# A trunk layer on eight cores: the opening in four stages, its first 96 matmuls in one block, one tree of branches moved and reordered

## The chip, the cores and the metric

One program runs on the 8 cores of one Trainium2 chip. The metric is the device time in microseconds of the slowest core. Each core loads its role (0 to 7) and runs the program of that role.

## The reference, cut to what matters

One layer for 4096 prompt rows and 64 sample rows of 1024 features, float32:

```python
mod = jax.nn.silu(c) @ w_ada + b_ada                     # c: one vector each for prompt and sample
shift, scale, gate = jnp.split(mod[:, None, :], 3, axis=-1)
h = _rmsnorm(x, norm_g) * (1.0 + scale) + shift
z = h @ w_in       # rq, rk, rv, rg (512 each), aq (512), ak, av (128 each), ag (512)
# retention over rq, rk, rv with a running state; windowed attention with sinks over aq, ak, av
y = jnp.concatenate([r_out * silu(rg), a_out * silu(ag)], axis=-1) @ w_out
x = x + gate * y                                          # then a last rmsnorm
```

## The kernel before, in words

**Tiles.** The prompt is cut into 32 tiles of 128 rows, the sample is one more. `OWN` gives each core its run of tiles (7, 6, 5, 4, 3, 3, 2, 2, core 0 also the sample). The retention state needs all earlier keys and values, so a core first computes rk and rv of every tile ahead of its own (its prefix: none on core 0, 25 tiles on core 5, 30 on core 7) and adds them up in one PSUM bank (`U`). For its own tiles it runs nine blocks of weights (`BLOCKS`: rk, rv, kv, aq, rq, rg, ag, o0, o1) in groups of up to three tiles.

**A dense product** (`D`, its second half `E`) is h of one tile by one block of weights, 128x1024 by 1024x512, in split precision: h and the weights each have a rounded part (`hh`, `wh`, cast by ScalarE) and a remainder (`hl`, `wl`, a subtraction on VectorE). Three passes of 8 matmuls (hh wh, hh wl, hl wh) make 24. The result lies in one of two banks, `z_bank`, and is evicted by ScalarE or VectorE; rk and rq are rotated by VectorE (three operations), from where `kT` transposes them.

**Preparing h.** `S` squares a tile's rows (ScalarE) and takes the power (GpSimd); `V` spreads the factor by a matmul and VectorE multiplies the transposed x; `P` applies shift and scale in eight instructions and casts; `L` is the remainder.

**Opening.** Eight pieces `A0` to `A7` of the modulation's weights, 1 MiB each and 128 input features by the 2048 columns of shift and scale, are multiplied with silu(c) into one bank as they land. Only with the last one is the sum whole; `M` copies it, transposes it and adds the biases. The first two blocks of weights (rk, rv) are loaded behind the eight pieces, 1 MiB a half, cast by `W` in quarters, remainders in `Wl`. Tiles 0 and 1 share `P` between ScalarE and VectorE (`SHARED_H`).

**Order.** `Plan._deal` deals all steps of a core into one list; every engine walks the list in order and does its part of each step, so an instruction that waits holds all that is behind it on its engine. SP issues all DMAs, in the list's order. A weight block's successor is loaded into the one staging buffer when its remainder is taken. `T` and `G` are late tables and the gate's modulation, from `background()`.

**Eight programs.** `on_each_core` (before: called first thing by every engine, after the loads that all share) reads the role and goes down a binary tree of `If`/`Else` to one of eight straight programs, in the order 0 to 7 in memory: core 0 never jumps, core 7 jumps three times, and all but the last jump past the others at their end. SP's last wait, for the stores of y, is inside its program.

Of the kernel before, what the change touches and what calls it, by code (L numbers as in the profile page):

```python
# [24 lines left out]
P = 128  # L25
# [19 lines left out]

OWN = [7, 6, 5, 4, 3, 3, 2, 2]
# [10 lines left out]
ADA_PIECES, GATE_PIECES = KC, KC // 2  # L57
# [5 lines left out]
SHARED_H = 2  # L63

LATE_LOADS = 1 + 1 + 1


class Plan:
# [3 lines left out]
    TURNED = ("G", "kT", "qT", "rT", "akT", "aqT", "pT", "pv", "aT", "V")  # L72
# [51 lines left out]
    def _deal(self):  # L124
# [6 lines left out]

        prepare = [x for m in range(M) for x in (("V", m), ("P", m), ("L", m), ("S", m + 2)) if x[1] < M]
# [68 lines left out]
        def background():  # L201
# [13 lines left out]
        def dense(block, key, weight, ends_block=False, ends_h=False):  # L215
# [5 lines left out]
            if block in ("o0", "o1"):  # L221
                need(("rT", key[1]), ("aT", key[1]))
            else:
                while ("L", self.h_of(key)) not in self.nth:
                    go_on_preparing()
# [4 lines left out]
            for step in between.get(nth_dense, ()):  # L230
                put(*step)
# [16 lines left out]
            if nth_dense:  # L248
                background()
            if key[0] == "pre":  # L250
                if block == "rv":
                    after(2, "U", key[1])
# [12 lines left out]

        for kind, i in (("A", 0), ("A", 1), ("A", 2), ("A", 3), ("S", 0), ("A", 4), ("V", 0), ("A", 5), ("A", 6), ("A", 7), ("M", 0),
                        ("W", 0), ("W", 1), ("P", 0), ("Wl", 0), ("Wl", 1), ("W", 2), ("W", 3), ("L", 0), ("Wl", 2), ("Wl", 3)):
            put(kind, i)
        between = {0: (("S", 1), ("V", 1), ("W", 4), ("W", 5), ("P", 1), ("Wl", 4), ("Wl", 5), ("W", 6), ("W", 7), ("S", 2),
                       ("Wl", 6), ("Wl", 7), ("L", 1)), 1: (("V", 2),)}  # L270
        prepare = [x for m in range(2, M) for x in (("V", m), ("P", m), ("L", m), ("S", m + 2)) if x[1] < M]
        prepare[0:4] = [("S", 3), ("P", 2), ("L", 2), ("S", 4)]
# [23 lines left out]

    def _number(self):
# [17 lines left out]
def build_program(nc, inputs, outputs, scratch):  # L315
    (x_rows, x_cols, mod_cols, w_ada, w_blocks, w_kv, state_ret, cache_kt, cache_k, cache_v, sink, final_g,
# [6 lines left out]
    with ctx:  # L323
# [34 lines left out]
        aq_t = sb("aq_t", [P, 2, 4, P])  # L358
        gates = sb("gates", [P, GATES, COLS])
        late_rows = sb("late_rows", [P, 2 * D])  # L360
        out_gate, fin_g = late_rows[:, 0:D], late_rows[:, D:2 * D]
        second_row = out_gate[:, :]
# [14 lines left out]
        def piece(n):  # L377
# [3 lines left out]
        neg_half, norm_eps, gn_eps = piece(4), piece(1), piece(4)  # L381
        ssq, mean_sq, rstd = piece(2), piece(2), piece(2)
        cols = piece(2 * KC + 3 * KC + KC)
        c_in = cols[:, 0:2 * KC].rearrange("p (c k) -> p k c", c=2)
        b_col = cols[:, 2 * KC:5 * KC]
        g_col = cols[:, 5 * KC:6 * KC]
        c_th = piece(2 * KC).rearrange("p (k c) -> p k c", c=2)
# [12 lines left out]
        ada_buffers = [ret[:, i].rearrange("p a n -> p (a n)") for i in range(GROUP)]  # L400
        ada_buffers += [h_place[:, low, 2:4].rearrange("p m n -> p (m n)") for low in range(2)]
        ada_buffers += [rx[:, 0:2].rearrange("p s a n -> p (s a n)"), p_sb[:, :, :].rearrange("p h n -> p (h n)"),
                        p_t[:, :, :, :].rearrange("p h k n -> p (h k n)")]
# [5 lines left out]
        mod_b, turned_b = qs_b, upd_b  # L409
# [5 lines left out]
        wide_set, old_loaded, fin_g_loaded, ada_used, mod_rows_out, mod_turned, mod_set, sink_set = (sem(n) for n in (  # L415
            "wide_set", "old_loaded", "fin_g_loaded", "ada_used", "mod_rows_out", "mod_turned", "mod_set", "sink_set"))
# [4 lines left out]
        stage_loaded, direct_loaded = ([sem(f"{n}{i}_loaded") for i in range(2)] for n in ("stage", "direct"))  # L421
        w_hi, w_lo = sem("w_hi"), sem("w_lo")

        second_row_loaded, row_loaded, ssq_done, mean_done, rstd_done, rstd_spread = (sem(n) for n in (
            "second_row_loaded", "row_loaded", "ssq_done", "mean_done", "rstd_done", "rstd_spread"))
        xt_loaded = [sem(f"xt{i}_loaded") for i in range(2)]
        rope_loaded = [sem(f"rope{i}_loaded") for i in range(H_RING)]
        h_done, h_hi, h_lo, late_half_done, late_half_hi = (sem(n) for n in ("h_done", "h_hi", "h_lo", "late_half_done", "late_half_hi"))
# [21 lines left out]
        x_added, f_sq, f_eps, f_mean_done, f_rstd_done, fin_done, y_stored, last_scaled, last_first_half = (sem(n) for n in (  # L450
            "x_added", "f_sq", "f_eps", "f_mean_done", "f_rstd_done", "fin_done", "y_stored", "last_scaled", "last_first_half"))
# [7 lines left out]
        def on_each_core(eng, program):  # L459

            core = eng.value_load(role[0:1, 0:1], min_val=0, max_val=CORES - 1)

            def among(first, past):
                if past - first == 1:
                    program(plans[first])
                    return
                middle = (first + past) // 2
                with eng.If(core < middle):
# [21 lines left out]
        def half_loaded(q):  # L490

            if q // 2 == 1:
                return direct_loaded[q % 2], 16
            return stage_loaded[q % 2], 16 * max(q // 2, 1)
# [942 lines left out]
```

## Time and profile before

| | us |
|---|---|
| median of 3 runs | 567.61 |
| lowest, highest | 566.18, 567.69 |
| the profiled execution | 566.17 |
| its span, slowest core (0) | 564.4 |
| spans of cores 1 to 7 | 520.5, 539.6, 541.7, 516.2, 554.6, 529.3, 557.9 |

On core 0 TensorE is busy for 513.3 us (91% of the span), VectorE 337.2, ScalarE 233.8. The page's chain of waits gives TensorE 75%, DMA 7%, ScalarE 6%. The median time from issue to landing of a 1 MiB weight half is 5.1 us. A time in the profile counts from the span's start.

### The profile page before, as it was taken

The page shows a single profiled execution, that of the slowest core. Times are in us where ns is not written, and L with a number is a line of the kernel's source. Part 1 is how long each engine was busy: PE and PEld are TensorE (multiplying, and loading weights), DVE is VectorE, ACT ScalarE, POOL GpSimd, SP SyncE. Part 2 cuts the span into 40 slices and gives each one's busy share as a digit, 9 for nine tenths or more (in the row PEclk, how much of TensorE's full clock was granted, in tenths as well). Part 3 has the DMA queues.
Part 4 walks back from the last instruction along what each step waited for, and adds up shares of the span by engine and source line. Part 5 has one row for each costly group of instructions (what it writes and reads, how often), then busy time and mean ns, then how long its engine had stood idle before and what let it go on. Part 6 is the DMA issues. An engine that isn't in the chain of part 4 may idle for free.

```text
span 564.4 us, 7642 instructions; the slowest of 8 cores (516.2 to 564.4 us)
## 1 busy us (share of the span) xinstructions
PE 513.3 (91%) x2820; PEld 419.2 (74%) x2820; DVE 337.2 (60%) x543; ACT 233.8 (41%) x465; POOL 32.1 (6%) x68
## 2 busy tenths in 40 slices
PE   1648988899999989999999999999999999799992
PEld 0015866777888868888897788887888887688882
DVE  0038455356686767766344677776666556777862
ACT  1036553427343459441153734345343253654411
POOL 1002100000000110010000000001001000000200
PEclk9968899799999999999999999999999999999998
DMA  7997379752422254453434122225344664324321
GB/s 214 343 341 257 109 257 296 258 226 80 161 75 77 74 172 170 154 199 111 150 144 155 56 93 77 94 73 159 119 141 151 194 228 161 132 93 150 111 113 25
DMA packets 21453, 87.39 MB, mean 155 GB/s; under 512 B 2296, under 2 KB 8448, under 8 KB 14240
## 3 DMA queue, kind: packets, MB, share of 16 engines
q1 hardware_dynamic: 21408, 86.82, 45.5%
q8 instruction: 25, 0.41, 0.3%
q14 instruction: 20, 0.16, 0.1%
HBM read 82.54 MB, written 4.33 MB: 154 GB/s over the span
## 4 chain that ended last, share of the span: by engine, by line
PE 75%; DMA 7%; ACT 6%; DVE 4%; issue 4%; POOL 2%; SPq 1%; DVEq 0%; ACTq 0%; POOLq 0%
PE bank L1227 29%; PE bank L1217 27%; DMA stage<-in_w_blocks 7%; PE bank L1161 5%; PE bank L1343 5%; PE bank L1326 3%; ACT x_t L795 2%; PE bank L1276 1%; PE bank L1287 1%; ACT p_sb L853 1%; PE bank L1288 1%; ACT wh L807 1%; PE bank L1263 1%; SPq L578 1%; PE bank L1236 1%
## 5 line engine op out<-in xcount | busy, mean ns | idle before, releaser
L961 DVE TENSOR_TENSOR wl<-stage,wh 128x1024 fp32r<-128x1024 f32 (+1 forms) x104 | 117.9, 1158 | 51.3 <-ACT wh L807 51.3
L807 ACT ACTIVATE wh<-stage 128x1024 fp32r<-128x1024 f32 (+1 forms) x104 | 100.2, 1003 | 68.3 <-DMA stage<-in_w_blocks 41.7
L1217 PE MATMUL bank<-wh,hh 128*128 128x512 f32 (+1 forms) x448 | 110.5, 389 | 5.3 <-ACT hh L801 3.6
L1227 PE MATMUL bank<-wh,hl 128*128 128x512 f32 (+1 forms) x448 | 106.3, 380 | 0.0
L1217 PEld LDWEIGHTS bank<-wh,hh 128*128 128x128 f32 x448 | 78.7, 191 | 23.7 <-issue 4.2
L1227 PEld LDWEIGHTS bank<-wh,hl 128*128 128x128 f32 x448 | 82.1, 193 | 16.3
L1227 PE MATMUL bank<-wl,hh 128*128 128x512 f32 (+1 forms) x224 | 61.5, 397 | 0.0
L1217 PE MATMUL bank<-wl,hh 128*128 128x512 f32 (+1 forms) x224 | 57.6, 379 | 0.0
L853 ACT ACTIVATE p_sb<-p_sb,small 128x256 f32<-128x256 f32 x64 | 31.6, 496 | 43.8 <-DVE small L1099 43.8
L1217 PEld LDWEIGHTS bank<-wl,hh 128*128 128x128 f32 x224 | 41.0, 191 | 8.1
L1227 PEld LDWEIGHTS bank<-wl,hh 128*128 128x128 f32 x224 | 38.5, 192 | 6.1 <-issue 0.7
L1217 PE MATMUL bank<-wh,y_t 128*128 128x512 f32 x128 | 32.2, 394 | 0.0
L1227 PE MATMUL bank<-wh,y_t 128*128 128x512 f32 x128 | 31.7, 390 | 0.0
L1087 DVE TENSOR_TENSOR p_sb<-bank,mask 128x512 f32<-128x512 f32 x32 | 19.9, 683 | 16.7 <-PE bank L1326 15.9
L1343 PEld LDWEIGHTS bank<-av_row,p_t 128*128 128x128 f32 x240 | 28.5, 192 | 0.5
L1343 PE MATMUL bank<-av_row,p_t 128*128 128x64 f32 x240 | 28.8, 273 | 0.0
L1227 PEld LDWEIGHTS bank<-wh,y_t 128*128 128x128 f32 x128 | 24.0, 188 | 5.2
L1217 PEld LDWEIGHTS bank<-wh,y_t 128*128 128x128 f32 x128 | 23.7, 188 | 4.8
L924 DVE TENSOR_TENSOR x_t<-x_t,bank 128x1024 f32<-128x1024 f32 x8 | 9.7, 1216 | 26.9 <-PE bank L1183 26.9
L832 ACT ACTIVATE gates<-bank 128x512 f32<-128x512 f32 x16 | 9.5, 595 | 38.3 <-PE bank L1227 34.7
L878 ACT ACTIVATE q_row<-rx 128x512 f32<-128x512 f32 x16 | 10.1, 631 | 34.5 <-DVE rx L1008 30.7
L795 ACT ACTIVATE x_t<-x_t,small 128x128 f32<-128x128 f32 x56 | 22.4, 484 | 4.1 <-DVE x_t L924 4.1
(125 smaller groups left out, 602.5 us busy)
## 6 DMA issues: line engine op xcount, KB each, us to landing
stage<-in_w_blocks SPq DMA_DIRECT2D x46, 1024.0 KB, 5.1
x_t<-in_x_cols SPq DMA_DIRECT2D x8, 512.0 KB, 4.2
late_rows<-in_w_ada SPq DMA_DIRECT2D x4, 1024.0 KB, 8.2
rx<-in_x_rows SPq DMA_DIRECT2D x8, 512.0 KB, 5.2
x_row<-in_x_rows SPq DMA_DIRECT2D x7, 512.0 KB, 4.9
out_y_own<-rx SPq DMA_DIRECT2D x7, 512.0 KB, 4.4
ret<-in_w_ada SPq DMA_DIRECT2D x3, 1024.0 KB, 12.6
stage<-in_w_kv SPq DMA_DIRECT2D x6, 512.0 KB, 4.5
```

The lines of the kernel that those rows point to most:

```text
L795: last = A(x_t[:, m % 2, k], x_t[:, m % 2, k], ACT.Identity, bias=h_shift[:, k, c:c + 1], scale=h_scale[:, k, c:c + 1])
L807: A(weight_quarter(wh, q), raw_quarter(q), ACT.Copy).then_inc(w_hi, 1)
L853: last = A(p_sb[:, h], p_sb[:, h], ACT.Exp, bias=s_bias[:, h:h + 1], scale=SCORE_SCALE, accum_out=p_sum[:, h:h + 1])
L878: A(q_row[:, :], rx[:, slot, half], ACT.Square, scale=D ** -0.5, accum_out=f_ssq[:, slot, half:half + 1]).then_inc(f_sq, 1)
L924: V.tensor_tensor(x_t[:, m % 2], x_t[:, m % 2], tr_of(plan, kind, key)[:, 0:P].unsqueeze(1).to_broadcast([P, KC, P]), ALU.mult).then_inc(t ...
L961: V.tensor_tensor(weight_quarter(wl, key), raw_quarter(key), weight_quarter(wh, key).bitcast(F32), ALU.subtract).then_inc(w_lo, 1)
L1087: last = V.tensor_tensor(p_sb[:, 2 * b:2 * b + 2], s_banks[b][:, :].rearrange("p (h k) -> p h k", h=2), mask[:, :].unsqueeze(1).to_broadca ...
L1161: last = nc.tensor.transpose(out[:, c * P:(c + 1) * P], rows[:, c * P:(c + 1) * P], ident[:, :])
L1217: mm(z_bank[d % 2][:, 0:n], a, b, start=i == 0, stop=False)
L1227: last = mm(z_bank[d % 2][:, 0:n], a, b, start=False, stop=i == half - 1)
L1326: last = mm(s_banks[2 * g + j // 2][:, c:c + n_cols], aq_t[rows, key % 2, j, :], keys[rows, :], start=True, stop=True, tile_position=(g * ...
L1343: last = mm(out[:, c:c + HD], p_t[:, h, part, :], values[:, g * HD:(g + 1) * HD], start=part == 0, stop=part == 1)
```

## The change

- **Modulation by columns.** `w_mod` is laid out so that two pieces (`A` 2s and 2s+1) hold all input features for 256 shift and 256 scale columns, which feed two of the eight feature chunks: stage s. Each stage has its own `MR` (copy), `MS` (four small matmuls with a 2-column matrix `fold` in place of transposes, biases), `H` (m, s) for tiles m = 0 (VectorE) and 1, 2 (ScalarE), and `HL`.
- **Loads.** Order: x of tiles 0 and 1, six pieces, quarters 0 and 1 of both first blocks (0.5 MiB each, straight by quarter), x of tile 2, the last two pieces, the other quarters, rows and x of tile 3, angles, the kv halves, x of tiles 4 and 5.
- **Row sums.** Tiles 0 to 2 get their sum of squares from the transposed x by matmuls with a column of ones (`Q`), not from rows.
- **The block of 96.** `D0` (s, m) does the three passes of stage s of tile m for both rk and rv: 12 matmuls; eight of them fill four banks with the first four products. The evictions `E` of these four come after.
- **Branches.** The whole opening is shared by all cores and lies ahead of the tree; the leaves lie in the order `LEAVES`, so cores 0, 7, 5 have 0, 1 and 1 jumps, core 4 three. SP waits for the last store behind the tree.
- **Background.** Preparation steps after the first products are redealt (`{1: 2, 2: 0, 3: 2, 4: 0, 6: 0}`), `T` has two steps rather than three, the gate's steps come two products later, `U` of the first two tiles too.

```diff
+FIRST = 3
+STAGES = 4
+FIRST_PRODUCTS = 4
+LEAVES = [0, 7, 5, 2, 3, 6, 1, 4]
...
+        prepare = [("V", 3), ("P", 3), ("S", 4), ("L", 3), ("V", 4), ("P", 4), ("S", 5), ("L", 4), ("S", 6)]
+        gate[0:0] = [None, None]
...
-            for _ in range(4):
+            for _ in range({1: 2, 2: 0, 3: 2, 4: 0, 6: 0}.get(nth_dense, 4)):
...
-                    after(2, "U", key[1])
+                    after(5 if nth_dense < FIRST_PRODUCTS else 2, "U", key[1])
...
+    def _open(self):
+        put(("Q", 0), ("Q", 1), ("V", 0), ("V", 1))
+        for s in range(3):
+            put(("A", 2 * s), ("A", 2 * s + 1), ("MR", s), ("MS", s), ("H", 0, s), ("H", 1, s), ("HL", 1, s))
+        put(("W", 0), ("W", 4), ("Wl", 0), ("Wl", 4), ("D0", 0, 0), ("W", 1), ("W", 5), ("Wl", 1), ("Wl", 5), ("D0", 0, 1), ("D0", 1, 0))
+        put(("Q", 2), ("D0", 1, 1), ("W", 2), ("W", 6), ("Wl", 2), ("A", 6), ("A", 7), ("MR", 3), ("Wl", 6), ("V", 2), ("D0", 2, 0))
+        put(("W", 3), ("W", 7), ("MS", 3), ("H", 0, 3), ("H", 1, 3), ("Wl", 3), ("Wl", 7), ("HL", 1, 3), ("D0", 2, 1))
+        put(("D0", 3, 0), ("D0", 3, 1), ("S", 3))
+        for s in range(STAGES):
+            put(("H", 2, s), ("HL", 2, s))
+        self.shared = len(self.steps)
...
-                    program(plans[first])
+                    program(plans[LEAVES[first]])
...
+                sp.wait_ge(ssq_done, 4)
+                sp.dma_start(x_row[:, :], x_rows[plan.tile_of_h(4)]).then_inc(row_loaded, 16)
...
-                            sp.wait_ge(ssq_done, 2)
+                            sp.wait_ge(first_lo[2], STAGES)
                             sp.dma_start(gate_sum[:, :], gate_bias_tab).then_inc(gate_bias_loaded, 16)
                             load_gate_piece(0)
...
-                sp.wait_ge(y_stored, 16 * (plan.n + 1))
+                sp.wait_ge(y_stored, 16 * (plan.n - 1))
...
+            on_each_core(sp, role_of(sp), program)
+            sp.wait_ge(last_stored, 2 * 16)
...
+                    elif kind == "D0":
+                        s, m = key
+                        pe.wait_ge(first_hi[m], s + 1)
+                        for some in ("hi hi", "lo hi", "hi lo"):
+                            if some == "lo hi":
+                                pe.wait_ge(first_lo[m], s + 1)
+                            a, b = (hl if some == "lo hi" else hh), (wl if some == "hi lo" else wh)
+                            for w in range(2):
+                                pe.wait_ge(w_lo if some == "hi lo" else w_hi, weights_through(STAGES * w + s))
+                                for k in range(2 * s, 2 * s + 2):
+                                    last = mm(first_banks[2 * m + w][:, :], a[:, m, k], b[:, w, k], start=k == 0 and some == "hi hi",
+                                              stop=k == KC - 1 and some == "hi lo")
+                                if s == STAGES - 1 and some == "hi lo":
+                                    last.then_inc(dense_done, 1)
...
-                        by_quarters = w < 2 and plan.first_dense_of_weight[w] == key
+                        by_quarters = w == 2 and not plan.prefix and plan.first_dense_of_weight[w] == key
...
-            on_each_core(pe, program)
+            place = role_of(pe)
+            steps_of(plans[0], plans[0].steps[:plans[0].shared])
+            on_each_core(pe, place, program)
```

## Rows read from the trace of the kernel before

**Rows 1.** The cores: microseconds from first to last instruction, mean granted TensorE clock

```profile
core 0: 564.4 us, clock 0.974
...
core 5: 554.6 us, clock 0.978
...
core 7: 557.9 us, clock 0.986
```

**Rows 2.** TensorE's timeline, core 0, opening: start, duration, instructions [idle before <- releaser]

```profile
12.65 1.94 PE L1171 MATMUL bank<-ret,gates 128*32 128x512 f32 x8 [12.65 <-DMA ret<-in_w_ada]
...
34.61 1.93 PE L1171 MATMUL bank<-p_t,gates 128*32 128x512 f32 x8 [2.07 <-DMA p_t<-in_w_ada]
...
42.05 3.78 PE L1217 MATMUL bank<-wh,hh 128*128 128x512 f32 x8 [3.58 <-ACT hh L801]
...
68.54 2.09 PE L1217 MATMUL bank<-wh,hh 128*128 128x512 f32 x8
...
74.11 0.60 PE L1161 MATMUL bank<-ident,ret 128*128 128x128 f32 x4
...
74.69 0.48 PE L1217 MATMUL bank<-wh,hh 128*128 128x512 f32 x1
```

**Rows 3.** Stretches of core 0: busy time of each engine, granted clock, DMA share, GB/s

```profile
40.00:50.00 10.00, 7.95 (x25) 6.42 (x26) 8.47 (x12) 7.72 (x14) 1.72 (x2) 0.63 0.98 332
...
100.00:110.00 10.00, 9.64 (x62) 7.89 (x63) 2.82 (x4) 3.60 (x11) 0.00 (x0) 0.73 0.87 311
```

**Rows 4.** TensorE's timeline, core 7, opening

```profile
27.06 4.07 PE L1171 MATMUL bank<-ret,gates 128*32 128x512 f32 x22 [27.06 <-issue]
...
76.49 2.09 PE L1217 MATMUL bank<-wh,hh 128*128 128x512 f32 x8
```

**Rows 5.** SP's DMA issues, core 7, around the tree of branches

```profile
26.35 3.29 SPq L718 DMA_DIRECT2D vdec<-in_vdec_tab  x1
...
52.12 0.34 SPq L611 DMA_DIRECT2D x_row<-in_x_rows  x1
```

**Rows 6.** ScalarE's timeline, core 0, opening

```profile
37.79 2.00 ACT L807 ACTIVATE wh<-stage 128x1024 fp32r<-128x1024 f32 x2 [27.57 <-DMA stage<-in_w_blocks]
...
39.70 1.63 ACT L795 ACTIVATE x_t<-x_t,small 128x128 f32<-128x128 f32 x4
...
41.37 0.63 ACT L801 ACTIVATE hh<-x_t 128x512 fp32r<-128x512 f32 x1
...
43.80 1.04 ACT L785 ACTIVATE late_rows<-late_rows 128x1024 f32<-128x1024 f32 x1
```

**Rows 7.** VectorE's timeline, core 0, opening

```profile
44.04 2.35 DVE L961 TENSOR_TENSOR wl<-stage,wh 128x1024 fp32r<-128x1024 f32 x2
...
56.28 0.68 DVE L910 TENSOR_TENSOR swap<-bank,rope 128x512 f32<-128x512 f32 x1
...
58.28 1.21 DVE L924 TENSOR_TENSOR x_t<-x_t,bank 128x1024 f32<-128x1024 f32 x1
...
69.23 0.88 DVE L1027 SCALAR_TENSOR_TENSOR st<-st,bank 128x128 f32<-128x128 f32 x4
```

**Rows 8.** Timeline of all engines, core 0, around the aq weights

```profile
98.83 1.06 ACT L807 ACTIVATE wh<-stage 128x1024 fp32r<-128x1024 f32 x1 [2.44 <-DMA stage<-in_w_blocks]
...
100.36 0.45 PE L1161 MATMUL bank<-ident,ak_row 128*128 128x128 f32 x1 [3.85 <-ACT av_row L821]
```

**Rows 9.** TensorE's waits, core 0: waiter <- releaser: us in total, times, longest

```profile
PE bank L1263 <- DVE ret L1018: 2.2, 1, 2.2
```

**Rows 10.** The chain of waits, core 0: start, duration, what

```profile
91.58 7.22 DMA stage<-in_w_blocks
...
551.67 2.73 PE bank L1227 x12
```

**Rows 11.** SP's last DMA issues, core 0 and core 7

```profile
558.95 0.60 SPq L694 DMA_DIRECT2D out_y_sample<-rx  x1
...
555.11 0.43 SPq L694 DMA_DIRECT2D out_y_own<-rx  x1
```

More of the change, by code:

```diff
@@ L223, in dense @@
             else:
-                while ("L", self.h_of(key)) not in self.nth:
+                while self.h_of(key) >= FIRST and ("L", self.h_of(key)) not in self.nth:
                     go_on_preparing()
@@ L264, in dense @@
                 after(1, "fin", own)
[L266 to L272, printed above, removed]
+        self._open()
         for i in range(self.prefix):
@@ L295, in _deal, with put @@
         assert not prepare
+    def _open(self):
+        def put(*steps):
+            for kind, *key in steps:
+                self._put(kind, key[0] if len(key) == 1 else tuple(key))
+        put(("Q", 0), ("Q", 1), ("V", 0), ("V", 1))
[8 more added lines that the diff above has]
+        self.shared = len(self.steps)
     def _number(self):
@@ L457, in wait, with role_of, on_each_core @@
                 eng.wait_ge(s, value)
-        def on_each_core(eng, program):
-            core = eng.value_load(role[0:1, 0:1], min_val=0, max_val=CORES - 1)
+        def role_of(eng):
+            return eng.value_load(role[0:1, 0:1], min_val=0, max_val=CORES - 1)
+        def on_each_core(eng, place, program):
             def among(first, past):
                 if past - first == 1:
-                    program(plans[first])
+                    program(plans[LEAVES[first]])
                     return
                 middle = (first + past) // 2
-                with eng.If(core < middle):
+                with eng.If(place < middle):
                     among(first, middle)
@@ L765, in _ @@
             g.memset(norm_eps, NORM_EPS)
+            g.memset(ones, 1.0).then_inc(ones_set, 1)
             g.memset(gn_eps, GN_EPS)
-            on_each_core(pool, program)
+            place = role_of(pool)
+            steps_of(plans[0], plans[0].steps[:plans[0].shared])
+            on_each_core(pool, place, program)
         @block.scalar
@@ L887, in _ @@
             A(c_th, c_in, ACT.Tanh, scale=0.5).then_inc(c_tanh, 1)
-            on_each_core(act, program)
+            place = role_of(act)
+            steps_of(plans[0], plans[0].steps[:plans[0].shared])
+            on_each_core(act, place, program)
         @block.vector
@@ L917, in rotate @@
                     seen["rotation"] += 1
[L919 to L920 removed]
+                for kind, key in steps:
+                    if kind == "Q":
                         m = key
[L922 removed]
+                        dve.wait_ge(ssq_summed, m + 1)
+                        wait(dve, rstd_done, m - 1)
+                        V.tensor_scalar(mean_sq[:, m % 2:m % 2 + 1], tr_of(plan, kind, key)[:, 0:1], NORM_EPS, None, ALU.add
+                                        ).then_inc(tr_emptied[plan.turn[kind, key] % 2], 1)
+                    elif kind == "V":
+                        m = key
+                        dve.wait_ge(*x_loaded(m))
+                        if m < FIRST:
+                            dve.wait_ge(ssq_done, m + 1)
@@ L1139, in _ @@
             V.tensor_scalar(c_wide[:, :, 0:2], c_silu, 0.5, None, ALU.mult).then_inc(c_ready, 1)
-            on_each_core(dve, program)
+            place = role_of(dve)
+            steps_of(plans[0], plans[0].steps[:plans[0].shared])
+            on_each_core(dve, place, program)
         @block.tensor
@@ L1162, in turn_rows @@
                     return last
-                for kind, key in plan.steps:
-                    if kind == "A":
-                        r = key
-                        if r == 0:
+                for kind, key in steps:
+                    if kind == "Q":
+                        out = tr_bank_free(kind, key)
+                        if key == 0:
+                            pe.wait_ge(ones_set, 1)
+                        pe.wait_ge(ssq_done, key + 1)
+                        for k in range(KC):
+                            last = mm(out[:, 0:1], squares[:, k], ones[:, 0:1], start=k == 0, stop=k == KC - 1)
+                        last.then_inc(ssq_summed, 1)
+                    elif kind == "A":
+                        s, part = divmod(key, 2)
+                        if key == 0:
@@ L1428 @@
     shared = {"in_" + n: v for n, v in laid.items()}
-    maps = [dict(shared, in_role=np.array([[core]], np.int32)) for core in range(CORES)]
+    maps = [dict(shared, in_role=np.array([[LEAVES.index(core)]], np.int32)) for core in range(CORES)]
     got = run_bass_kernel_spmd(nc, maps, core_ids=list(range(CORES))).results
```

328 lines of the change are left out of this document (198 added, 130 removed).

## The prediction

> **What bounds the kernel now.** I read the spans of the cores first [rows 1]: core 0 is the last to end, at 564.4 us, core 7 ends 6.5 and core 5 9.8 us before it. So core 0 sets the time until it gains 6.5 us more than core 7. Then TensorE's timeline of core 0 [rows 2], because the page gives PE 91% of the span: what is not product is the opening. Eight pieces of modulation land one after another, the first at 12.65 and the last at 34.61 us, which is 3.14 us for a MiB, and the first dense product starts at 42.05. After that the engine still does not run freely: the fourth product ends at 74.11 and the fifth (rk of tile 2) starts at 74.69, where four products of 24 matmuls, 5.57 us each by the pair 68.54 and 74.11, would take 22.3; they took 32.1. Of this distance the reader sees two causes: the first eight matmuls take 3.78 us, where eight take 2.09 later, and the granted clock is 0.63 in that stretch [rows 3], a mix of the levels 1.2 and 2.4 GHz after an engine that had mostly waited; and the weights of the second product land late.
>
> Core 7 has another opening [rows 4]: its first modulation matmul runs at 27.06, and not a DMA released it but "issue". Core 0 takes no jump in the tree of `If`s around the eight programs, core 7 takes three. SP of core 7 shows the same [rows 5]: its last shared DMA is issued by 29.64, the first behind the tree at 52.12, 22.5 us for three jumps, 7.5 each, with all DMA engines full. At the end of the program [rows 11], the time from the start of the last store's issue to the end of the span is 5.4 us on core 0, but 2.8 on core 7, whose program lies last and has nothing to jump over. So a jump in quiet costs about 2.6 us.
>
> **The opening, step by step (core 0).** *Landing.* The changed order puts x of tiles 0 and 1 (1 MiB) and six pieces (6 MiB) ahead, as many bytes as lay ahead of the sixth piece before. Its place is 12.65 + 5 x 3.14 = 28.4 us. Its four matmuls take 1.9, the copy `MR` 0.7, four small ones and the three small VectorE operations of `MS` about 1.5 (before, with full transposes, ScalarE began to scale at 39.70 [rows 6], 3.2 after the last piece's matmuls): shift and scale of stage 2 stand at 32.5. ScalarE, in order, scales tile 1's stage (two of 0.41 and a copy of 0.4, from [rows 6]) and casts two weight quarters at 0.95 each; these landed at 30 and 31.5. TensorE can start at 34.8 instead of 42.05, 7.2 us earlier.
>
> *Products.* 96 matmuls at 0.227 (twelve take 2.73, [rows 10]) are 21.8. The engine comes out of waits as before, so I charge the same slow start: 12 matmuls lose 2.7. Between the parts lie work that had been hidden or had lain earlier: sums `Q2` 1.3, `A6` and `A7` 2.1, `V2` and `MS3` 0.9. Sum 28.8: the 96 matmuls end at 63.6. No wait is added, since what each part needs is there: W2, W6, W3, W7 land between 44 and 49 (11.6 to 13.6 MiB by 3.14), pieces 6 and 7 by 42.4. VectorE has its own chain behind `A7` (two low parts of 1.2 each, the multiplication of tile 2 of 1.2, `MS3`, stage 3 of tile 0, two low parts, tile 1: [rows 7]) and ends about 59.8, one us ahead of the last low-part matmuls. Before, four products ended at 74.11.
>
> *Handover.* The real price comes here. The rotation of product 0 had run beside product 1; now the four evictions stand in line behind the 96. ScalarE ends shared work at about 63.5: `MS3` is done at 56, then tile 1's stage 1.3, the square of tile 3 1.2 [rows 6], tile 2 in four stages of 1.25. VectorE follows with the last low part at 64.1. Then on core 0, from [rows 7]: rotation 2.0 (three operations), `VD0` 0.7 (one of that width), x of tile 3 1.2, the state update 0.9, the second rotation 2.0, the key transpose on TensorE 0.6. In all 7.4 with handshakes: rk of tile 2 starts at 71.6, against 74.69. TensorE has 2.4 us of small work in these 8 us. So of 10.5 us gained at the end of the four products 3.1 are left.
>
> *Behind it.* A pause of this size brings the slow start again (the wait of 3.85 at 100.36 was followed by a clock of 0.73, [rows 3, 8]): -2.6. On the other side the 2.2 us for which an update waited for `VD` [rows 9] go away, as ScalarE has that eviction done 2 us ahead. At the end of rk of tile 2 core 0 is 2.7 ahead.
>
> *The next weights.* [rows 8] show ScalarE's queue held by the cast of the aq half: the cast waited for its load until 98.83, and the chain of waits gives that load 7.22 us [rows 10], because gate piece, tables and x shared the engines; behind that cast stand the kv evictions, and TensorE waits 3.85 for them. The change issues `T0` and `T1` right behind the handover, at 64 to 66: 2.3 MiB, through by 74. The aq halves then land in about the page's median of 5.1. Of the wait 1.8 us go, 2.4 stay, and of the 2.1 lost to the slow clock behind it (0.27 of the 8 us with products) one goes too: +2.8 together.
>
> *The end.* SP waits for the last store behind the jump instead of ahead of it. The write (about 2.3) and the jump (2.6) then overlap: +2.1 on core 0.
>
> **Sum, core 0**: 2.7 + 2.8 + 2.1 = 7.6, and 0.4 for kv's by-quarter waits, 8.0: span 556.4. The profiled execution took 566.17 for a span of 564.4, 1.8 around it, and the median of the three runs is 1.4 above that: 556.4 + 3.2 = 559.6.
>
> **Core 7.** The branch now lies at 64, when one MiB at most is in flight, and the new order of leaves leaves one jump. It costs between 2.6 [rows 11] and 7.5 [rows 5]; I take 3, as the traffic is nearer to that of the end. Its fifth product needs just two of the three operations of one rotation: 64.1 + 3 + 1.4 = 68.5 against 76.49 [rows 4], 8.0 less 0.9 for the moved `U0` and 2.6 for the slow start: 4.5, and I allow up to 3 more, should its later waits for gate pieces shrink as core 0's aq wait [rows 8]. Span 550.4 to 553.4, below core 0. Core 5 gains as much and the end's 2.1 besides. The jump would have to cost more than 6 to put core 7 last.
>
> The Trainium skill (Runtime: NRT & Kernel Launch, Instruction fetch mechanics) says that a taken branch outside the two pages held forces a DMA for the target; this trace agrees, with 14.4 us between core 0's and core 7's first matmul. Its page DMA: Bandwidth & Descriptors (Queues, rings and completion order) says that an engine alternates between queues packet by packet, by which a fetch would hardly notice a full queue and core 7 would come out as with a jump of 2.6; the trace does not bear that out, a jump took 7.5 there.
>
> **Rivals.** (a) *The handover is cheap*: the clock stays at its upper level through the pause, and the aq halves land in 3.6. For it: small matmuls do run in the pause. Core 0 gains 2.6 + 1 + 1.5 more, span 551.3, and core 7 at 551 to 553 is as late: 554.5 to 556. (b) *The jump in the middle is dear*: all engines jump at once while SP's queue fills. At 7.5 for each, core 7 gains nothing (8.0 - 4.5 - 0.9 - 2.6), ends at 557.9 and is last: 561 to 562. With the opening itself 2 us later on all cores, 563.5. (c) *Slower*: interleaved stages and two banks in turn keep the TensorE clock at 1.2 GHz through all 96 matmuls. The remaining 84 would lose 0.227 each, 19 us, and core 0 would end 11 us later than now, at 578. It decides from 35 slow matmuls beyond the twelve. Against it: the engine is fed without a gap, and before it rose after 12 matmuls even so. (d) *Nothing gained*: the evictions, the jump and the aq wait give all back, 566 to 569; this needs 8 us that I have not found.
>
> **Numbers.** Forecast (557 to 561.5, core 0 last) 0.47; (a) 0.22; (b) 0.17; (c) 0.06; (d) 0.08, of which half lies within 0.3% (565.9 to 569.3, about what a measurement of this kernel can tell from no change) and half just below. Faster 0.47 + 0.22 + 0.17 + 0.04 = 0.90, same 0.04, slower 0.06. Unknown costs: the slow start 0 to 5.3 in two places, the jump 2.6 to 7.5, the aq landing 3.6 to 7.3. Range: 553.5 to 564.
>
> **What would show it.** Right: first dense matmul near 35 on every core, the 96 in one block to 63.6, then some 8 us on core 0 with only transposes and an update, 4 to 5 us on core 7; the first matmuls of each block at about 0.47; gate piece and tables issued before 70; core 0's last store within 3.5 us of its end. Wrong: a dense start past 38 (a landing behind), waits for `wl` inside the block (VectorE's chain), a jump over 6 us (issue ahead of VectorE's rotation), or core 7 last.

## The result and the profile after

The changed kernel takes **591.1 us** (median of 4 runs, 587.4 to 591.3) against 567.7 for the kernel before in the same call: ratio 1.038, interval 1.033 to 1.044. Times are medians of all runs; ratios leave out the runs in which some of the cores ran at a lowered clock, or which were over 1.5% longer than the fastest of their kernel. I had forecast 559.6 and "faster" with a chance of 0.9. The forecast is wrong, and of the wrong sign.

The spans of the cores in the profile after, the first thing to look at:

```profile
core 0: 585.6 us, clock 0.954
...
core 5: 557.5 us, clock 0.988
...
core 7: 556.5 us, clock 0.981
```

Beside [rows 1] core 7 gained 1.4 us, core 5 lost 3, and core 0 lost 21.2 and is alone at the end. The other five cores lost 4.5 to 13.3 us, but end at 546.2 or earlier. So what sets the time happened on core 0. TensorE's waits on core 0 (line, releaser: total, times, longest) name it:

```profile
PE bank L1281 <- ACT late_rows L858: 11.8, 2, 10.6
PE bank L1374 <- DMA late_rows<-in_w_gate: 8.3, 1, 8.3
PE bank L1402 <- ACT ret L900: 6.3, 1, 6.3
PE bank L1271 <- DVE ret L1008: 5.1, 2, 3.1
...
PE bank L1485 <- DVE y_t L1179: 1.9, 1, 1.9
```

To read the place of each loss I set the start of every dense product of core 0 against the same product before. After minus before: fifth product +7.9, ninth (kv of tile 2) +1.1, tenth (aq of tile 0) **+11.3**, between 10.9 and 12.5 until the 22nd (+11.3 there), then **+21.1** from the 25th on, constant again but for 1.5 at the end; the stretch behind the last product is 1.3 shorter. So there are three steps, and little is lost in between.

**First step: the handover.** TensorE of core 0, to be held against [rows 2]:

```profile
10.56 3.54 PE L1281 MATMUL bank<-small,late_rows 128*128 128x1 f32 x16 [10.56 <-ACT late_rows L858]
15.32 3.58 PE L1281 MATMUL bank<-small,late_rows 128*128 128x1 f32 x16 [1.21 <-ACT late_rows L858]
...
20.56 3.20 PE L1291 MATMUL bank<-h_place,gates 128*32 128x512 f32 x16
...
37.58 2.08 PE L1313 MATMUL bank<-wh,hh 128*128 128x512 f32 x4 [2.92 <-ACT wh L893]
...
66.52 1.07 PE L1313 MATMUL bank<-wl,hh 128*128 128x512 f32 x4
69.61 0.63 PE L1271 MATMUL bank<-ident,ret 128*128 128x128 f32 x4 [2.03 <-DVE ret L1008]
...
76.73 2.05 PE L1402 MATMUL bank<-ret 128*128 128x128 f32 x8 [6.26 <-ACT ret L900]
81.83 1.09 PE L1271 MATMUL bank<-ident,ret 128*128 128x128 f32 x4 [3.06 <-DVE ret L1008]
82.57 3.04 PE L1355 MATMUL bank<-wh,hh 128*128 128x512 f32 x8
```

The dense start is at 37.58 and the block of 96 ends at 67.6; it has no wait in it. Then come 15.0 us in which TensorE does four small things. The longest wait is the first state update's, 6.26 us for line 900, an eviction. ScalarE in that stretch:

```profile
66.92 0.58 ACT L900 ACTIVATE ret<-bank 128x512 f32<-128x512 f32 x1
70.28 0.60 ACT L922 ACTIVATE ret<-bank 128x512 f32<-128x512 f32 x1 [2.78 <-PE bank L1271]
71.83 3.18 ACT L881 ACTIVATE aq_t<-aq_t,small 128x128 f32<-128x128 f32 x8 [0.95 <-DVE aq_t L1024]
75.04 1.06 ACT L887 ACTIVATE hh<-aq_t 128x1024 fp32r<-128x1024 f32 x1
76.00 0.58 ACT L900 ACTIVATE ret<-bank 128x512 f32<-128x512 f32 x1
```

The reader is to see the order: the second value eviction (rv of tile 1, at 76.00) had its data since 67.6, but stands behind the whole of `P3`. And the update needs just that eviction, because its bank `upd_b` is now also the bank of the fourth product: the diff has `pe.wait_ge(z_emptied[1], 2)` in `upd`.

**Second step: the gate piece.** TensorE ahead of the tenth product, and SP (three issues in the first row, two in the second):

```profile
117.76 1.94 PE L1374 MATMUL bank<-late_rows,gates 128*32 128x256 f32 x16 [8.34 <-DMA late_rows<-in_w_gate]
119.62 3.29 PE L1355 MATMUL bank<-wh,hh 128*128 128x512 f32 x8
```

```profile
97.98 9.14 SPq L639 DMA_DIRECT2D stage<-in_w_blocks  x3
107.17 12.95 SPq L628 DMA_DIRECT2D late_rows<-in_w_gate  x2
```

With two `None` ahead of the gate's steps, G0 comes behind W15 (the last quarter of the aq weights) in the list. SP therefore issues the next gate piece only when the tenth weight half has found its buffer free, at 106.80, and the piece follows at 107.17; it lands 10.45 us later (the chain of waits), and G1 stands ahead of a product. Behind the wait eight matmuls take 3.29 us instead of 1.98.

**Third step: a row of x.** ScalarE and TensorE at the first output products (o0):

```profile
224.88 1.06 ACT L874 ACTIVATE x_row<-x_row 128x1024 f32<-128x1024 f32 x1 [3.27 <-DMA x_row<-in_x_rows]
225.84 0.18 ACT L874 ACTIVATION_READ_ACCUMULATOR x_row<-x_row 128x1 f32 x1
225.93 0.58 ACT L918 ACTIVATE gates<-bank 128x512 f32<-128x512 f32 x1
```

```profile
227.89 7.02 PE L1485 MATMUL bank<-av_row,p_t 128*128 128x64 f32 x32 [1.91 <-DVE y_t L1179]
```

S5 had been put behind P4 in the list of preparation. P4 is held back until its h buffer is free, so S5 and S6 come close one behind the other, and as S6 waits for its row, the eviction of the gates (line 918) and all that depends on it stands behind it in ScalarE's queue. The 32 short matmuls behind the wait take 7.02 us, twice their usual 3.52 (the chain of waits).

Core 7, to be held against [rows 4]:

```profile
65.07 1.07 PE L1313 MATMUL bank<-wl,hh 128*128 128x512 f32 x4
70.87 0.46 PE L1323 MATMUL bank<-ident,small 128*128 128x128 f32 x2 [4.73 <-issue]
71.86 3.41 PE L1355 MATMUL bank<-wh,hh 128*128 128x512 f32 x8 [0.53 <-DVE ret L1004]
```

Its fifth product starts 4.6 us earlier than before, and its one jump shows as "issue" 4.73, idle time in which the engine waited for nothing that the profile shows.

### The profile page after: what moved, and what is told of

The parts are those of the page before. It is cut to its first block, busy times and chain, and to the rows that moved or that the text cites. A ratio compares the mean times of both kernels' runs of the same rounds, so it can differ in the third digit from the quotient of the medians.

```text
span 585.6 us, 7859 instructions; the slowest of 8 cores (529.5 to 585.6 us)
## 1 busy us (share of the span) xinstructions
PE 528.3 (90%) x2896; PEld 438.2 (75%) x2896; DVE 342.6 (59%) x567; ACT 235.4 (40%) x467; POOL 30.9 (5%) x66
## 4 chain that ended last, share of the span: by engine, by line
PE 78%; ACT 6%; DVE 6%; DMA 4%; issue 3%; ACTq 1%; POOL 1%; DVEq 0%; SPq 0%; POOLq 0%
PE bank L1365 27%; PE bank L1355 26%; PE bank L1485 5%; PE bank L1271 5%; PE bank L1313 3%; PE bank L1468 3%; DMA late_rows<-in_w_gate 2%; PE bank L1281 2%; PE bank L1291 1%; PE bank L1415 1%; PE bank L1402 1%; PE bank L1427 1%; ACT p_sb L940 1%; PE bank L1428 1%; ACTq L482 1%
## 5 line engine op out<-in xcount | busy, mean ns | idle before, releaser
L893 ACT ACTIVATE wh<-stage 128x1024 fp32r<-128x1024 f32 (+1 forms) x104 | 100.3, 1003 | 44.1 <-PE bank L1365 25.7
L1355 PE MATMUL bank<-wh,hh 128*128 128x512 f32 (+1 forms) x416 | 103.5, 392 | 0.3 <-ACT wh L893 0.3
L1365 PE MATMUL bank<-wh,hl 128*128 128x512 f32 (+1 forms) x416 | 96.4, 374 | 0.0
L1355 PEld LDWEIGHTS bank<-wh,hh 128*128 128x128 f32 x416 | 74.6, 195 | 16.9 <-issue 3.4
L1365 PEld LDWEIGHTS bank<-wh,hl 128*128 128x128 f32 x416 | 74.3, 188 | 14.5
L1365 PE MATMUL bank<-wl,hh 128*128 128x512 f32 (+1 forms) x208 | 55.9, 391 | 0.0
L1355 PE MATMUL bank<-wl,hh 128*128 128x512 f32 (+1 forms) x208 | 52.7, 375 | 0.0
L1355 PEld LDWEIGHTS bank<-wl,hh 128*128 128x128 f32 x208 | 37.8, 190 | 7.4
L1365 PEld LDWEIGHTS bank<-wl,hh 128*128 128x128 f32 x208 | 35.2, 189 | 5.7 <-issue 0.7
L1485 PE MATMUL bank<-av_row,p_t 128*128 128x64 f32 x240 | 32.2, 293 | 1.9 <-DVE y_t L1179 1.9
L1485 PEld LDWEIGHTS bank<-av_row,p_t 128*128 128x128 f32 x240 | 31.6, 210 | 2.8 <-DVE y_t L1179 2.3
L949 ACT ACTIVATE p_t<-bank 128x512 f32<-128x512 f32 x16 | 9.6, 597 | 33.0 <-PE bank L1271 33.0
L817 POOL TENSOR_TENSOR small<-gn_mv,small 128x4 f32<-128x4 f32 x8 | 3.2, 402 | 343.3 <-DVE gn_mv L1155 343.3
```

The costliest lines, as they stand in the source:

```text
L893: A(weight_quarter(wh, q), raw_quarter(q), ACT.Copy).then_inc(w_hi, 1)
L1355: mm(z_bank[d % 2][:, 0:n], a, b, start=i == 0, stop=False)
L1365: last = mm(z_bank[d % 2][:, 0:n], a, b, start=False, stop=i == half - 1)
L1485: last = mm(out[:, c:c + HD], p_t[:, h, part, :], values[:, g * HD:(g + 1) * HD], start=part == 0, stop=part == 1)
```

## The experiments

Each kernel differs from the changed one by what its diff shows; e4 to e10 build on each other, as said. Product times are core 0's.

**e1, the first value eviction no longer behind P3.**

```diff
-            for _ in range({1: 2, 2: 0, 3: 2, 4: 0, 6: 0}.get(nth_dense, 4)):
+            for _ in range({1: 0, 2: 0, 3: 4, 4: 0, 6: 0}.get(nth_dense, 4)):
```

> The changed kernel with one edit: behind the second product (rv of tile 0 to rv of tile 1 on core 0) no background step is placed, and four instead of two behind the fourth, so that ScalarE's eviction of rv of tile 1, for which the first state update waits, no longer stands behind V3 and P3. Theory (the orders of steps cost the time, each by its own wait): the wait of 6.3 us ahead of the first update goes, P3 then lies behind the rk of tile 2, and that product starts at 77.4 instead of 82.57; core 0 and the time fall by 5, to 586 of 591. Rival (what costs is the block and its handover as such: slow clock, branch, evictions in line; a wait that is moved comes back as another): rk of tile 2 stays at 81 to 83, and the time at 590 to 592.

Measured: 584.9 us, ratio to before 1.030 (1.023 to 1.036). The update's wait fell to 1.27 us, and the pause behind the block from 15.0 to 10.2. The fifth product started at 79.69, not 77.4; 1.4 of that is this profile's later dense start. The wait was P3's, and at this place the rival (waits merely move) is refuted. That the time follows is not shown by this run alone: its interval overlaps that of the changed kernel (1.033 to 1.044), and in its profile, of the longest of the four runs, the gain on core 0 is lost again by the end (the last product starts 1.2 us later than in the changed kernel).

**e2, the gate one step earlier.**

```diff
-        gate[0:0] = [None, None]
+        gate[0:0] = [None]
```

> The changed kernel with one edit: one None instead of two ahead of the gate's steps, so G0 lies ahead of the ninth half of weights in SP's order as in the kernel before. Theory: the wait of 8.34 us of TensorE for the gate piece at the ninth product goes, and with it the clock that falls behind it; the ninth and tenth products of core 0 stay +1 against before instead of +11.3; time 581 of 591. Rival: the gate piece is late because the transfers in that stretch are more than the queues carry, then the wait for it becomes one for the aq half of about the same size, 588 to 591.

Measured: 583.9 us, ratio 1.032 (1.024 to 1.039). Between ninth and tenth product 0.4 us were lost instead of 10.2; SP issued that gate piece at 101.29, and TensorE no longer waits for it. But the ninth product now stands at +8.6, not +1.1. An aq half takes 6.48 us to land (the chain of waits) against 5.17 in the changed kernel, ScalarE waits for it ahead of the kv evictions, and TensorE waits for these 2.79 us against 1.51:

```profile
100.92 6.48 DMA stage<-in_w_blocks
```

```profile
108.96 0.45 PE L1271 MATMUL bank<-ident,ak_row 128*128 128x128 f32 x1 [2.79 <-ACT av_row L907]
```

So the rival is right in part: a wait for the aq half came, but a smaller one. From the fifth to the tenth product the changed kernel loses 3.4 us (+7.9 to +11.3) and this one gains 1.8 (+10.8 to +9.0): the gate's place is worth 5.2 us on core 0 by these two profiles, half of the step of 10.2. What makes the aq half late stays open, as in e3, with the gate in its late place, it takes 6.47 too. The time's interval overlaps that of the changed kernel.

**e3, S5 ahead of the blocked P4.**

```diff
-        prepare = [("V", 3), ("P", 3), ("S", 4), ("L", 3), ("V", 4), ("P", 4), ("S", 5), ("L", 4), ("S", 6)]
+        prepare = [("V", 3), ("P", 3), ("S", 4), ("L", 3), ("V", 4), ("S", 5), ("P", 4), ("L", 4), ("S", 6)]
```

> The changed kernel with one edit: in the list of preparation S5 stands ahead of P4 instead of behind it, so that it doesn't stay behind the blocked P4 until the ag product. Theory: ScalarE no longer stands 3.27 us for a row of x ahead of the sample's gates, TensorE's pv isn't held, the step from +11.3 to +21.1 between products 21 and 24 of core 0 falls to about 1 to 2, time 582 of 591. Rival: the step comes from the clock alone (pv at its lower level because of the wait ahead), and the gates come late for another reason: 588 to 591.

Measured: 582.2 us, ratio 1.027 (1.020 to 1.034). From the 14th product to the 27th the distance to before is +13.5 without change: the third step is gone. The same stretch of TensorE:

```profile
227.14 1.08 PE L1355 MATMUL bank<-wl,y_t 128*128 128x512 f32 x4
228.06 3.68 PE L1485 MATMUL bank<-av_row,p_t 128*128 128x64 f32 x32
```

No wait, and 3.68 us instead of 7.02: the clock was a consequence of the wait, not its cause. The net worth is 8.6 us, as the changed kernel goes from +12.4 at the 20th product to +21.1. The gate's wait is 3.60 us here, and the step between ninth and tenth product 5.4: its size depends on when the core comes there.

**e4, all three edits.**

> The changed kernel with the three edits of the single runs together. Theory: they add, 591 - 5 - 10 - 10 = 566, core 0 at about 560 and core 7 at 556 to 563 as the spans go, so about the time before (567.6), within 1% of it either way. Rival (each loss is given back elsewhere): 575 or more.

Measured: 573.1 us, ratio 1.014 (1.008 to 1.019), clear of the changed kernel's 1.033 to 1.044. So three orders of steps make up about two thirds of the loss (3.8% before, 1.4% now). It is 7 us above the expectation. In this profile the pause stayed (10.7 us, fifth product 82.75) and the opening was slow:

```profile
21.64 3.64 PE L1291 MATMUL bank<-h_place,gates 128*32 128x512 f32 x16
26.09 1.86 PE L1301 MATMUL bank<-small,q_row 128*128 128x2 f32 x8 [0.81 <-DVE q_row L1031]
27.89 1.93 PE L1291 MATMUL bank<-p_sb,gates 128*32 128x512 f32 x8
...
38.59 1.87 PE L1301 MATMUL bank<-small,q_row 128*128 128x2 f32 x8 [0.81 <-DVE q_row L1031]
43.37 2.08 PE L1313 MATMUL bank<-wh,hh 128*128 128x512 f32 x4 [2.92 <-ACT wh L893]
```

Here no piece of the modulation is waited for. The chain is TensorE's own: two row sums of 3.5 us, small matmuls, handshakes of 0.8. In the profiles of the changed kernel and e1 to e4, eight cores each, A0 starts 10.0 us after Q0 on all forty, and the dense start comes 26.4 to 27.9 us after Q0 on 32 of them, 30.6 on one and 31.7 on seven. Those seven are like this one, where eight A matmuls take 1.93 us to the end; in the others they drop to about 1.05.

**e6, e4 with Q1, V0 and V1 behind the first two pieces.**

```diff
-        put(("Q", 0), ("Q", 1), ("V", 0), ("V", 1))
+        put(("Q", 0))
         for s in range(3):
-            put(("A", 2 * s), ("A", 2 * s + 1), ("MR", s), ("MS", s), ("H", 0, s), ("H", 1, s), ("HL", 1, s))
+            put(("A", 2 * s), ("A", 2 * s + 1), ("MR", s), *((("Q", 1), ("V", 0)) if s == 0 else ()), ("MS", s),
+                *((("V", 1),) if s == 0 else ()), ("H", 0, s), ("H", 1, s), ("HL", 1, s))
```

> The kernel of e4_all_three with another order of the opening: the row sum of tile 1 (Q1) and V0, V1 stand behind the first two pieces' matmuls (A0, A1) instead of ahead. Theory (the opening of the changed kernel is bound by TensorE's own chain of small matmuls and its handshakes, not by the landing of the pieces: in the five profiles at hand A0 starts 10.0 us after Q0 on every core, and the dense start follows Q0 by 26.5 to 28.5, or by 31.5 where the clock stays at its lower level): the dense start follows Q0 by 2 us less on every core, time 571 of 573. Rival (the pieces' landing bounds it): the distance between Q0 and the dense start stays, time 573.

Measured: 567.3 us (10 runs), ratio 1.003 (0.999 to 1.006). The dense start follows Q0 by 22.8 to 25.7 us on four cores and by 28.8 on the other four: about 3 us less in each of the two kinds. So TensorE's chain bounds the opening, not the landing. The gain of 6 us over e4 is more than 3; e4's median has few runs, and I don't explain the rest.

**e7, e4 with the handover's work behind the first half of the fifth product.**

```diff
-                after(2, "upd", own)
+                after(max(2, 9 - now[0]), "upd", own)
 ...
             elif block == "rk":
-                after(2, "kT", own)
+                after(max(2, 9 - now[0]), "kT", own)
```

> The kernel of e4_all_three with the work of the handover on core 0 moved: the key transposes kT0, kT1 and the first state update stand behind the first half of the fifth product (rk of tile 2) instead of ahead of it. They were ahead since the plan counts the first four products as steps in time, though their matmuls now lie ahead of all of it. Theory (the pause of 10.7 us behind the block is a chain rotation, transpose, update, state, rotation, transpose, of which the product needs only the first 1.4 us): it starts 1.5 to 3 us after the block, 8 to 9 us earlier on core 0, no slow first matmuls behind it, core 0 at 561; core 7 at 558 to 563 is as late; time 562 to 566, not slower than before. Rival (the pause comes back as a wait of the same chain inside the product or at the sixth): 570 or more.

Measured: 564.5 us (10 runs), ratio 0.999 (0.997 to 1.002). TensorE of core 0:

```profile
67.53 1.07 PE L1313 MATMUL bank<-wl,hh 128*128 128x512 f32 x4
68.44 0.38 PE L1323 MATMUL bank<-ident,small 128*128 128x128 f32 x2
69.84 2.08 PE L1355 MATMUL bank<-wh,hh 128*128 128x512 f32 x8 [1.02 <-DVE ret L1004]
71.77 1.08 PE L1355 MATMUL bank<-wl,hh 128*128 128x512 f32 x4
72.69 0.60 PE L1271 MATMUL bank<-ident,ret 128*128 128x128 f32 x4
74.87 0.66 PE L1271 MATMUL bank<-ident,ret 128*128 128x128 f32 x4 [1.59 <-DVE aq_t L1024]
```

The pause is 1.2 us, the first eight matmuls behind it take 2.08 instead of 3.04, and the slow start is gone with the pause. What comes back in the product is one wait of 1.59. The rival (570 or more) is refuted.

**e5, e7 with the leaves in the old order.**

```diff
-LEAVES = [0, 7, 5, 2, 3, 6, 1, 4]
+LEAVES = [0, 1, 2, 3, 4, 5, 6, 7]
```

> The kernel of the run named e7_hand_behind_d4, with the leaves of the tree of Ifs in the order of the cores again, so that core 7 takes three jumps instead of one, core 2 one instead of two, core 4 one instead of three. Theory (a jump in the middle costs 5.4 us of each engine, by the pause between the last product of the block and the next one in the profile of the changed kernel: 6.1 to 7.4 on the cores with one jump, 11.5 to 13.3 with two, 17.1 with three): core 7 loses 11 us against e7 and is the last to end, at 569 to 574, core 4's pause falls from 17 to 6, time 571 to 576. Rival (the jumps of all engines lie beside each other and beside work; what differs between the cores is contention): core 7 stays within 3 us of e7 and the time within 1% of it.

Measured: 569.3 us (10 runs), ratio 1.006 (1.003 to 1.009), 4.8 us above e7. Core 7 ended last in the profile at 568.9. Its pause:

```profile
70.31 1.07 PE L1313 MATMUL bank<-wl,hh 128*128 128x512 f32 x4
85.50 0.77 PE L1323 MATMUL bank<-ident,small 128*128 128x128 f32 x2 [14.12 <-issue]
```

14.12 for three jumps; core 7 of e7, with one, has 2.85 at this place. In the profiles of the changed kernel and e1 to e11, seven cores each, this idle time is 2.2 to 5.8 us with one jump (36 cores, median 3.5), 6.8 to 10.8 with two (36, median 8.7) and 12.2 to 15.7 with three (12, median 14.3); core 0, without a jump, has none. Core 4's whole pause fell from 17.1 in the changed kernel (three) to 6.3 (one), core 2's from 11.5 (two) to 6.1. (These two are counted from the start of the block's last matmul.) The rival would have kept core 7 within 3 us of its 560.5 and is refuted in that; its other half, a time within 1% of e7, came true (0.8%). The time lies below the expected 571 to 576: of the 12.6 us by which core 7's fifth product is later than in e7 (2.3 of them a later dense start), 8.4 are left at its end.

**e8, e7 with the opening of e6.**

> The kernel of e7 with the opening of e6. Theory: 2 us less than e7 on every core, 560 to 564, below the 566 to 568 of the kernel before. Rival: same as e7.

Measured: 562.1 us (10 runs), ratio **0.995** (0.991 to 0.999). In its profile (558.9, one of its fastest runs) core 0 ends 7.5 us earlier than in the profile before, core 7 2.7.

**e9, e8 with SP's wait for the last stores ahead of the jump again.**

```diff
-                sp.wait_ge(y_stored, 16 * (plan.n - 1))
+                sp.wait_ge(y_stored, 16 * (plan.n - 1)); sp.wait_ge(last_stored, 2 * 16)
```

> The kernel of e8 with one edit: SP waits for the last two stores inside its program again, ahead of the jump to the end, as in the kernel before. Theory (write and jump overlap on core 0 in the changed kernel, term of the sum: 2.1 us): core 0's distance from the last product's start to the end of the span grows by 2, to about what it was before (15.6 us, the changed kernel has 13.9 to 14.3), and the time by up to 2: 564 of 562. Rival (the end waits for the write alone, the jump was always hidden): no difference.

Measured: 563.4 us, ratio 0.994 (0.992 to 0.996). SP's last store is issued at 554.48 for a span of 560.0, which leaves 5.5 us, as before [rows 11]; in e8 it is 552.77 for 556.9, 4.1. The edit is worth 1.4 on core 0, not 2.1; in the time it can't be told from nothing.

**e10, e8 with five idle matmuls ahead of Q0.**

```diff
-                            pe.wait_ge(ones_set, 1)
+                            pe.wait_ge(ones_set, 1); pe.wait_ge(c_ready, 1); c_flat = gates[:, GATES - 1, 0:KC * 32]; [mm(mod_b[:, 0:KC * 32], c_flat[:, 0:P], c_flat, start=True, stop=True) for _ in range(5)]
```

> The kernel of e8 with five matmuls of fp32, 128x128 by 256 columns, whose result nothing reads, ahead of the first row sum (Q0), where TensorE waits 7 us for the first x. Nothing else is changed. Theory (the opening is bound by TensorE's small matmuls at the lower of its clock's levels; it rises late or not at all in it as the engine comes out of a wait): with work ahead of Q0 the clock is up earlier, the row sums take 1.8 instead of 3.5 us, no core has the opening at the lower level to its end, and the dense start follows Q0 by 19 to 22 us instead of 22.4 to 28.8; time 559 to 561. Rival (the level is set otherwise, or the landing of the pieces bounds the opening): the distance stays at 22.4 to 25.4 on most cores, time 562 or above it.

Measured: **559.9 us**, ratio **0.987** (0.985 to 0.989), the fastest kernel of the study. The time lies in the expected range, but by luck: the expected mechanism is refuted, as the dense start follows Q0 by 22.6 to 26.6, no less than in e8 (22.4 to 25.4), and Q0 takes 3.4 to 3.6 us on the other seven cores. TensorE of core 0, and its granted clock (the number ahead of the last two) in three stretches of the opening:

```profile
4.05 4.59 PE L1278 MATMUL bank<-gates 128*128 128x256 f32 x10 [4.05 <-DVE gates L1245]
10.90 2.67 PE L1281 MATMUL bank<-small,late_rows 128*128 128x1 f32 x16 [2.26 <-ACT late_rows L858]
13.51 3.64 PE L1291 MATMUL bank<-h_place,gates 128*32 128x512 f32 x16
17.07 3.57 PE L1281 MATMUL bank<-small,late_rows 128*128 128x1 f32 x16
```

```profile
11.00:14.00 3.00, 3.00 (x20) 2.69 (x24) 0.16 (x1) 0.32 (x1) 0.15 (x1) 0.65 0.87 285
14.00:17.00 3.00, 3.00 (x16) 0.34 (x8) 0.00 (x0) 0.73 (x1) 0.41 (x1) 0.50 1.02 352
...
26.00:29.00 3.00, 2.03 (x20) 1.25 (x20) 1.63 (x7) 0.33 (x2) 0.00 (x0) 1.00 0.96 303
```

The clock was up when Q0 began (2.67 us, part of it fast) and fell to 0.50, 1.2 GHz, within it. Why the kernel is some 2 us faster than e8 nevertheless stays open. One thing may bear on it: none of the eight cores in its profile has the slow kind of opening (28.8 us behind Q0), which four have in e6 and two in e9. But none has it in e8 either, and eight cores are too few to tell.

**e11, the changed kernel with the edit of e7 alone.**

> The changed kernel with the edit of e7 alone: the key transposes and the first state update behind the first half of the fifth product; the gate's and the preparation's orders as in the changed kernel. Theory (the losses are independent): the pause of core 0 behind the block falls from 15 to 2 us; the waits for the gate piece and for the row of x stay, and as what they wait for is released by products, they move ahead with them; time 576 to 580 of 591. Rival (the loads come at a time of their own, so a core that is earlier waits longer): rk of tile 2 is 12 us earlier, but the ninth product less than 5, time 585 or more.

Measured: 582.4 us. I go by core 0 alone: spans of 576.2 to 581.1 in six runs against 582.8 to 589.3 in six of the changed kernel. The fifth product starts at 69.21. Of 13.4 us gained there against the changed kernel 11.2 are left at the tenth product and 9.5 near the end. The gate wait stays (5.4), and the x row's with it. The time lies between the two expected ranges (576 to 580, 585 or more), and the ninth product came 8.3 us earlier, where the rival had less than 5: losses of this kind move along with the core, but not wholly.

## Why the prediction was wrong, step by step

The sum was made for core 0: -8.0. It came out as +21.2. The 29.2 between them:

- **Dense start**, predicted 34.8, measured 37.58: 2.8. I took the landing of the sixth piece as the bound. It was TensorE: two row sums of 3.54 and 3.58 us in front of A0. I had priced `Q2` at 1.3 (it took 1.84) and `Q0`, `Q1` not at all, as I took them for hidden in the time of the pieces; e6 shows that they were not.
- **The 96 products**, 28.8 predicted, 30.0 measured. This step held: no wait inside, about 14 slow matmuls, and rival (c), a clock that stays low, did not occur.
- **"No wait is added" and "Handover" are the steps that failed.** Predicted 8.0 us from the end of the block to rk of tile 2 (71.6), measured 15.0 (82.57). With the two lines above, core 0 is here 11.0 us behind the forecast. The diff shows the new wait in `upd` on the fourth product's bank, and I did not ask what stands in front of its eviction on ScalarE. e1 shows 4.8 of these 7 us to be P3's. More telling is e7: the handover need not exist. Transposes and update were due by a count of products, and moving the products' matmuls ahead of that count had put all of it in front of the fifth product. I listed that chain in detail and never asked whether the fifth product needed it.
- **Behind it and the next weights**: predicted 2.8 net gain, the loss shrank by 6.8 from the fifth to the ninth product. The direction held. That more was absorbed because core 0 came later and found its loads landed is my reading: in e11, where it came early, 1.7 were gained there, but in e2, where it came later still, only 2.2. (My two parts of the aq wait, 1.8 and 2.4, also add up to 4.2, where [rows 8] has 3.85.)
- **The background re-dealt**: steps of 10.2 (gate piece) and 9.8 (row of x) in this profile, not in my sum at any price. Their net worth, with what is gained just ahead of each, is some 14 us: 5.2 by e2 and 8.6 by e3. The change lists them among its parts, and I named the first in words only. [rows 8] had shown how ScalarE's queue, held by one load, stops TensorE for 3.85 us; the third step is the same pattern at another place, and the second its like on SP, whose gate load stands behind a weight load that waits. Together they cost more than the handover. e2 and e3 show each by itself.
- **Near the end and the end**: 1.5 lost at one late product, and +1.4 rather than +2.1 for the last store (e9).
- **Core 7 and the jump**: predicted 3 us for its jump and a fifth product at 68.5; measured 4.7 in this profile (2.2 to 5.8 in all of them, see e5) and 71.9, of which 2.5 us are the later end of the block (66.1 instead of 63.6). The jump lies within my bounds of 2.6 to 7.5, and core 7 did not become last. Its span of 556.5 is above my 550.4 to 553.4. The rows held a third price that I wrote down and did not divide: 14.4 us between the first matmuls of core 0 and core 7, for three jumps, are 4.8 each, and three jumps measured 14.3.

None of my rivals was what happened. (d), everything given back, came nearest, and I wrote that it "needs 8 us that I have not found". They were there to be found in the order of the list. With the three orders, the handover and the opening put right the kernel is 0.5% faster than the one before (e8), and with the idle matmuls 1.3% (e10), near the forecast's 1.4%. But these gains come by edits that the prediction does not have, so they don't bear out its sum.

## What to carry to other kernels

When a change moves a block of work inside a list that all engines walk, go through the steps that are placed by counting that work: each small step keeps its count and loses its place. For every new wait, name the instruction it waits for and then what stands ahead of that instruction on its own engine. And a re-dealt background (one `None`, one pair swapped) is an edit with a price: here two of them cost core 0 some 14 us, more than the 8.0 that the whole change was forecast to give.

## What the runs showed of the hardware

- A row sum on TensorE costs what its weight loads cost. Matmul and weight load of the sums on core 0 (Q0, Q1 and Q2 together), and a weight load of the modulation (operation by operation: busy time, mean ns of one):

```profile
L1281 PE MATMUL bank<-small,late_rows 128*128 128x1 f32 x48 | 9.0, 317 | 11.8 <-ACT late_rows L858 11.8
L1281 PEld LDWEIGHTS bank<-small,late_rows 128*128 128x128 f32 x48 | 8.9, 284 | 11.9 <-issue 10.5 <-ACT late_rows L858 1.3
...
L1291 PEld LDWEIGHTS bank<-ret,gates 128*32 128x32 f32 x24 | 0.8, 131 | 1.9 <-issue 1.9
```

  A float32 row sum by eight matmuls with one column takes 3.54 us at the lower level (in e10 the one at 17.07 takes 3.57 beside a granted clock of 0.50) and 1.84 at the upper (Q2 at 48.74 us in the changed kernel, beside 1.00), that is 0.22 and 0.115 for each of 16 records. With two columns (line 1301) eight records take 1.87 and 1.05, so a single column is hardly cheaper for being narrow. The Trainium skill (TensorE: Matmul & The Clock Gate, LDWEIGHTS) says that a weight load's time goes by the columns of the stationary operand; the trace agrees in the direction, as a load of 128 columns takes 284 ns in these sums on the mean and one of 32 columns 131 in the modulation. That the loads set the time of a sum is seen in their 8.9 us beside 9.0 us of matmuls.
- The granted clock reads 1.00 in e4 from 12 to 43 us, though the small matmuls take the doubled time there; in e10, where a change of the clock was recorded earlier, the same durations stand beside 0.50. My reading, which no run tested, is that the column shows full speed until the first change is recorded; durations tell more there.
- A jump in the middle of the program leaves TensorE idle: 2.2 to 5.8 us for one, 6.8 to 10.8 for two, 12.2 to 15.7 for three (84 core profiles, see e5). The Trainium skill (Runtime: NRT & Kernel Launch, Instruction fetch mechanics) says that such a branch waits for its target's page to be fetched; the traces agree in that the idle time goes by the number of jumps, and in e5 it moves with them from core 4 to core 7. That it is a fetch no row here shows.
